# w_down in three pieces per output half, placed where the weight ring stands

### Which function is being tuned?

```python
h2 = _rmsnorm(x, norm2_g) * (1.0 + sc2) + sh2
a, val = jnp.split(h2 @ w_up, 2, axis=-1)
ac, new_ffn = _causal_conv(a, ffn_buf, ffn_conv_w)
x = x + g2 * ((jax.nn.gelu(ac, approximate=False) * val) @ w_down)
```

### Which lines change?

Each half of w_down (22 row blocks of 512 columns) is cut into pieces of 8, 8 and 6 blocks in place of 6, 6, 5 and 5. In the ring every piece takes 4096 columns, a third of it, in place of 3072. The first piece of a chunk no longer goes to column 0 whatever the ring's head is: it goes where the head stands, or to 0 when it wouldn't fit, as every other load does. Everything else follows from the piece count, `NPC`. The transposes of the next chunk's norm move: they stood one behind each piece from the second on; now two are done within each of the second and third pieces of the first half (after token tiles 2 and 5) and one at the end of each following piece until none is left.

```diff
-DOWN_JF = [(0, 6), (6, 12), (12, 17), (17, 22)]
+DOWN_JF = [(0, 8), (8, 16), (16, 22)]
+NPC = len(DOWN_JF)
...
@@ order_down
             for tt in range(2):
-                out += [("dn", 1, p, tt) for p in range(3)]
+                out += [("dn", 1, p, tt) for p in range(NPC - 1)]
             for tt in range(2):
-                out.append(("dn", 1, 3, tt))
+                out.append(("dn", 1, NPC - 1, tt))
             for tt in range(2, n):
-                out += [("dn", 1, p, tt) for p in range(4)]
+                out += [("dn", 1, p, tt) for p in range(NPC)]
             continue
-        for p in range(4):
-            out += [("dn", h, p, tt) for tt in range(n)]
-            if pre and h * 4 + p >= 1:
-                out.append(pre.pop(0))
+        for p in range(NPC):
+            for tt in range(n):
+                out.append(("dn", h, p, tt))
+                if pre and h * NPC + p >= 1 and tt in ((2, 5) if h * NPC + p < 3 else (5,)):
+                    out.append(pre.pop(0))
...
-        "wdn": 3072}
+        "wdn": 4096}
...
@@ ring_plan
-        if head + size > RING or (key[0] == "wdn" and key[2:] == (0, 0)):
+        if head + size > RING:
             head = 0
```

More of the change, by code:

```diff
@@ L164, in load_list @@
         out += [("wup", ci, jf) for jf in range(NJF)]
-        out += [("wdn", ci, h, p) for h in range(2) for p in range(4)]
+        out += [("wdn", ci, h, p) for h in range(2) for p in range(NPC)]
     return out
@@ L1295, in down_stage @@
                     h, p, tt = item[1:]
-                    if p < 3:
+                    if p < NPC - 1:
                         continue
@@ L1372, in pool_program @@
                 if key == ("wv", LAST):
-                    e.wait_ge(S["pe_dn"], at("pe_dn", LAST - 1, 1, 3, ntiles(LAST - 1) - 1))
+                    e.wait_ge(S["pe_dn"], at("pe_dn", LAST - 1, 1, NPC - 1, ntiles(LAST - 1) - 1))
                     e.dma_start(out=ar_o, in_=ckT_d[:, 0:6, :]).then_inc(S["d_kc"], 16)
```

### Where does the old version spend its time?

The page is one execution under the profiler, slowest core; times in us unless marked ns, Lnnn a source line. Parts: engine busy times, 40 slices in busy tenths (PEclk is TensorE's granted clock), DMA queues, the critical chain, the costliest instruction groups (busy, mean ns, idle before and its releaser), DMA issues.

```text
span 1467.9 us, 27849 instructions; the slowest of 8 cores (1453.8 to 1467.9 us)
## 1 busy us (share of the span) xinstructions
PE 1263.3 (86%) x9508; PEld 721.1 (49%) x9508; DVE 640.8 (44%) x1363; ACT 572.5 (39%) x1201; POOL 93.5 (6%) x179
## 2 busy tenths in 40 slices
PE   0596889897999999988999799799689889879977
PEld 0354545453565446555564465444474545444433
DVE  0233443226566445444325466635305432546625
ACT  3423433116545533444214544442304431445512
POOL 0000000000010000000000110001000000101010
PEclk9799999999999999999999899899759999989999
DMA  9947553863688669633463555286953447466374
GB/s 191 146 106 120 104 102 87 144 115 65 107 134 151 123 117 188 183 66 58 79 123 58 99 102 88 35 167 103 226 97 57 82 80 143 79 109 113 59 130 111
DMA packets 36215, 163.25 MB, mean 111 GB/s; under 512 B 4656, under 2 KB 7600, under 8 KB 29232
## 3 DMA queue, kind: packets, MB, share of 16 engines
q0 software_dynamic: 27120, 130.62, 52.4%
q1 hardware_dynamic: 8960, 30.85, 6.5%
HBM read 282.11 MB, written 13.89 MB: 202 GB/s over the span
## 4 chain that ended last, share of the span: by engine, by line
PE 54%; DVE 14%; ACT 12%; DMA 10%; issue 9%; DVEq 1%; ACTq 1%; SPq 0%; POOL 0%; POOLq 0%
PE ps L366 36%; PE ps L703 11%; DVE B_sb L1255 5%; DVE C_sb L1250 4%; ACT ge L917 4%; DMA arena<-cv 3%; PE ps L572 2%; ACT pT L843 2%; DMA x<-xin 2%; DMA ring<-wmg_t 2%; PE ps L520 2%; DMA ring<-wdn_t 2%; ACT hT L780 2%; DVE pT L1125 2%; ACT xn L758 1%
## 5 line engine op out<-in xcount | busy, mean ns | idle before, releaser
L366 PE MATMUL ps<-hT,ring 128*128 128x512 bf16 (+2 forms) x4608 | 759.6, 322 | 54.1 <-ACT hT L780 19.9
L366 PEld LDWEIGHTS ps<-hT,ring 128*128 128x128 bf16 x4608 | 414.4, 99 | 364.5 <-issue 95.9
L703 PE MATMUL ps<-ring,arena 128*128 128x512 bf16 x748 | 167.5, 384 | 18.3 <-DMA ring<-wdn_t 17.7
L917 ACT ACTIVATE ge<-B_sb 128x512 bf16<-128x512 bf16 (+2 forms) x132 | 66.6, 505 | 172.5 <-DVE B_sb L1255 172.5
L366 PE MATMUL ps<-arena,ring 128*128 128x512 bf16 (+2 forms) x768 | 125.8, 317 | 0.0
L703 PEld LDWEIGHTS ps<-ring,arena 128*128 128x128 bf16 x748 | 73.1, 99 | 106.9 <-issue 24.5
L1262 DVE TENSOR_TENSOR arena<-ps,ge 128x512 bf16<-128x512 f32 (+2 forms) x132 | 70.8, 536 | 102.9 <-ACT ge L917 102.0
L366 PEld LDWEIGHTS ps<-arena,ring 128*128 128x128 bf16 x768 | 70.1, 98 | 48.2
L882 ACT ACTIVATE sga<-ps 128x512 bf16<-128x512 f32 (+2 forms) x48 | 22.7, 473 | 163.8 <-PE ps L366 111.5
L843 ACT ACTIVATE pT<-ps 128x1024 bf16<-128x1024 f32 (+1 forms) x68 | 63.7, 943 | 54.5 <-PE ps L551 54.4
L1207 DVE TENSOR_TENSOR C_sb<-ps,sga 128x512 bf16<-128x512 f32 (+2 forms) x48 | 25.7, 536 | 133.6 <-PE ps L366 132.8
(11 more groups left out here) (127 smaller groups left out, 1063.6 us busy)
## 6 DMA issues: line engine op xcount, KB each, us to landing
ring<-wup_t POOLq DMA_DIRECT2D x66, 512.0 KB, 5.8
ring<-wmg_t POOLq DMA_DIRECT2D x24, 1024.0 KB, 9.1
ring<-wcv_t POOLq DMA_DIRECT2D x24, 768.0 KB, 9.5
ring<-wdn_t POOLq DMA_DIRECT2D x12, 768.0 KB, 8.4
x<-xin SPq DMA_DIRECT2D x17, 512.0 KB, 13.8
y<-x SPq DMA_DIRECT2D x17, 512.0 KB, 8.7
ring<-wadaT_t POOLq DMA_DIRECT2D x8, 1024.0 KB, 14.1
ring<-wdn_t POOLq DMA_DIRECT2D x12, 640.0 KB, 8.3
```

The costliest lines, as they stand in the source:

```text
L366: ins = e.matmul(ps[:, b, 0:n], lhsT=lhs(kc), rhs=rhs(kc), start=(kc == 0), stop=(kc == 7))
L703: ins = e.matmul(ps[:, tt, 0:512], lhsT=AR[:, jf, tt * 128:(tt + 1) * 128], rhs=wv[:, jf - a, :], start=(jf == 0), stop=(jf == NJF - 1))
L917: e.activation(out=ge[buf][:, 0:n], in_=B_sb[buf][:, 0:n], func=AF.Gelu).then_inc(S["act_ge"], tick("act_ge", ci, jf, gi))
```

### How fast was the old version?

| | us |
|---|---|
| median of 3 runs | 1473.24 |
| lowest and highest | 1471.15, 1474.01 |
| the profiled execution, its own time | 1469.44 |
| its span on the slowest core (5) | 1467.9 |
| spans of the 8 cores | 1453.8 to 1467.9 |
| TensorE busy | 1263.3 (86%) |
| VectorE busy | 640.8 (44%) |
| ScalarE busy | 572.5 (39%) |

### Faster or slower?

Run time went down by 1.1%.

| | before | changed |
|---|---|---|
| median, us | 1473.62 (4 runs) | 1458.33 (4 runs) |
| lowest, us | 1471.15 | 1453.22 |
| ratio, 95% interval | | 0.9887 (0.9849 to 0.9925) |
| profiled execution: time, span on its slowest core, us | 1469.44, 1467.9 (core 5) | 1455.45, 1453.9 (core 3) |
| spans of the 8 cores, us | 1453.8 to 1467.9 | 1437.9 to 1453.9 |

The changed kernel is 1.1% faster. Its median includes one execution of 1533.64 us, in which the cores of one die had a granted clock of 0.89 to 0.92; all ratios, and all medians further down, leave out executions in that slower state. The other three of the changed kernel took 1453.22, 1455.45 and 1461.21 us.

What follows compares the result with a forecast made beforehand. TensorE was taken as the bound, stalled twice between up- and down-projection. Stalls of 9.42 and 7.82 us plus 2 for slow matmuls, less 1.2 and 0.5, gave 17.5 us: 1473.2 to 1455.7, predicted 1456, range 1449 to 1463 us.

Steps and rivals of the forecast that it cites:

- Both stalls vanish, 17.2 us: Before the first down matmul of chunks 1 and 2: TensorE's waits of 9.42 and 7.82 us for w_down should go.
- the first piece would be asked for some 22 us ahead: At the natural place, piece 0 falls on w_up tiles 16 and 17, so is asked for four w_up tiles ahead.
- Chunk 0 gains nothing: Down-projection of chunk 0: the ring reaches column 0 by itself there, so no gain.
- The slow first matmuls behind each stall give back 2 us: First down matmuls of chunks 1 and 2: a gapless hand-over returns part of 3.1 us; 2 us in the sum.
- The last half of the last chunk waits longer for its larger pieces, 1 to 2 us: Last chunk's second half: pieces larger and issued later relative to use, so its 0.43 us wait becomes 1 to 2 us.
- The transposes closer together cost under 1 us: Next chunk's norm transposes: moving six closer together may cost under 1 us; 0.5 us in the sum.
- The feared 2.5 us at each of eight: Rival: transposes within pieces outrun ScalarE, a guessed 2.5 us each, 20 us, giving 1476 us; chance of slower 0.02.
- Nothing else changes: Rest of the kernel: matmul count and bytes stay equal; the sum has no term for other stages.
- The sum of 17.5 us: Whole kernel: 9.42 + 7.82 + 2 - 1.2 - 0.5 = 17.5 us saved.

Runs made afterwards that it cites:

- the second comparison: The changed kernel, unaltered, run again as control beside the kernel before on one chip: 1454.62 against 1470.92 us, ratio 0.9896.

### Why was the prediction right?

In short: a rule that forced the first w_down piece of each chunk to column 0 of the weight ring laid it, in chunks 1 and 2, on the two w_up tiles used last, so TensorE stood 8.6 us before each of two down-projections. Removing that rule is nearly the whole gain. With the rule alone taken out of the kernel before, the time fell from 1470.92 to 1455.89 us; with the three pieces (and the transposes' new order) alone, the rule kept, it rose to 1475.62 us; both together gave 1454.62 us on the same chip, and 0.9887 of the kernel before in the first comparison (medians 1458.33 and 1473.62 us). Predicted were 1456 us and a range of 1449 to 1463 us.

- *Both stalls vanish, 17.2 us.* Right. The mean gaps over the cores went from 8.6 and 8.6 us to none. Forecast was that the first piece would be asked for some 22 us ahead in chunk 1, against a landing of 8 to 9 us: it was issued 22.1 us ahead there and 18.9 us in chunk 2, and a piece of 1024 KB landed in 8.5 us in the median.
- *Chunk 0 gains nothing.* Right: its down-projection took 60.8 us before and 60.7 us after.
- *The slow first matmuls behind each stall give back 2 us.* The mechanism was right, and the size too: with the clock behind the former stalls at 1.00 in place of 0.78, the first 72 matmuls of chunk 1 took 1.4 us less on the slowest cores (17.29 and 15.86 us), and those of chunk 2 took 219 ns in place of 231 ns each, 1.5 us over 122. Of this, waits of 0.36 and 0.50 us for VectorE are to be taken off, which stand there since the stalls no longer hide them; that leaves some 2 us. As a mean of the cores the down-projection of chunk 1 shortened by 1.2 us (61.3 to 60.1).
- *The last half of the last chunk waits longer for its larger pieces, 1 to 2 us.* Right: 1.7 us as a mean of the cores, 1.4 us in a second profile of the same kernel, against 0.6 us before, and 0.5 us with four pieces once the rule was taken out.
- *The transposes closer together cost under 1 us.* Right: in both profiles of the changed kernel they waited 0.7 to 0.8 us for ScalarE in all, as a mean of the cores, and not at all before. The feared 2.5 us at each of eight, which would have made the kernel slower than before, did not occur. But the mechanism exists: on one core of the second profile two transposes waited 1.92 and 1.39 us, and with the rule put back one waited 2.81 us.
- *Nothing else changes.* This was the missing term of the sum. Chunk 2 up to the end of its up-projection took 388.6 and 387.5 us in two profiles of the changed kernel, against 385.1 us. From the end of chunk 1's down-projection to the first convolution step it was 86.6 and 85.7 us against 84.4 us. The load of the cached values, which that part waits for, landed at the same time as before; the matmuls on the values behind it took 30.1 and 30.0 us in place of 28.0 us, and 1.9 and 1.7 us of that were waits for instructions, as each ended within 1.7 us of the arrival of a 16 KB block of the program. Before, such waits fell ahead of the landing and were hidden. Why they moved was not tested. One weight load that now runs at the same time, held back as before the change, took 1 to 2 us off that part, in one profile. The last 1 us, in the gate stage and behind it, is not explained.

The sum of 17.5 us thus came out as 15.5 us between profiles (1452.3 to 1436.8, in means over cores up to the last down matmul; 14.2 us with the first profile), as 16.3 us between the medians of the second comparison (1470.92 and 1454.62 us), and as 16.7 us by the ratio of the first comparison (0.9887 of 1473.62 us). That 1456 us was met so closely owes something to luck: the missing term of 2 to 3 us is smaller than the scatter, as three runs of the changed kernel alone spread over 8 us, 1453.22 to 1461.21.

The three-piece cut does little by itself. With the forced place it costs 4.7 us (1475.62 against 1470.92), 2.7 us of it in the gaps, as the load waited for is larger; without it, it is 1.3 us ahead of four pieces, inside the intervals. Four pieces without the rule made the query and key stage of the last chunk 7.1 us longer, as its weights fell across late-freed loads; against the kernel before 4.9 us of that remained at the end of the chunk's up-projection.

### What carries over to other kernels?

In a ring buffer, a load's start is set by what lies under it, not by how much room the ring has: list for each load the last user of the columns that it takes. As the loads are issued in one fixed order, one that must wait also holds back all behind it. A forced restart of the ring is free where the head is at the start anyway (chunk 0) and costs a whole landing where it jumps back onto the newest loads. When a placement rule goes, list the starts of all the later loads again: the gain was where it was expected, but the next chunk's loads moved too. A stage that ends with the landing of one load hides what happens ahead of that landing and nothing behind it, so look at which side of it a wait lies on. And of a change of two parts, try each alone: here one held nearly all of the gain, and the other alone was a loss.

### What did the runs show of the hardware?

- A stall costs more than its length: behind 9.4 us of idling TensorE's granted clock was 0.78 over the next 7.3 us, and the 72 matmuls there took 17.29 us against 15.86 us (8 in 1.89 and 64 in 13.97) without the gap.
- A larger load lands later, and a median over issues of different crowding hides it. The first w_down piece, asked for alone once the rule was gone, landed in 7.4, 7.1 and 7.5 us in the three chunks with 768 KB, and in 8.4, 8.2 and 8.6 us with 1024 KB (means of 8 cores; written as bf16, read as f32). The medians over all issues were 8.4 us for 768 KB before the change, where up to four were issued at once, and 8.5 us for 1024 KB after it. The Trainium skill, page "DMA: Bandwidth & Descriptors", section "Anatomy of one DMA — SWDGE (gpsimd) path", gives a fit of 2.0 us plus the bytes over 436e3 per us. As an estimate by that page this is 4.4 us for the 1024 KB written, or 6.8 us for the 2048 KB read. The measured landings are longer by either count, so the measurement decides.
- When the awaited load was the larger one and its successors were queued with it, its landing grew from 7.6 us to 9.1 and 8.8 us, and the gap from 8.6 us to 10.1 and 9.8 us.
- TensorE can wait for its own program. In runs of small matmuls (8 to 256 columns) of the sample stage it stood idle for 0.7 to 5.8 us with no partner in the profile, 82 times in six profiles of 8 cores, and every time it went on 0.8 to 1.7 us after a 16 KB packet of the queue named "instruction" had arrived. In the run of matmuls of 8 columns this came to as much as 2.1 to 2.9 us on a core in every kernel with three pieces, and to no more than 0.3 us with four.
- The load of the cached values, 1024 KB in rows of 512 bytes, took 43 to 49 us to land (means of the cores), against 8.5 us for a w_down piece of the same size.
